# The last gate projection of the merge moves from behind the attention passes into the last two of them

## The diff under test

Gate unit 11 joins `ATT_GATES` (range 12 becomes 14): its two token tiles are now computed in iterations 18 and 19 of the pass loop. ScalarE copies the result out of PSUM in iteration 20 (`gate_out`, as for the other gates), and converts the next unit of the ring there, ahead of Ln. VectorE's conversion of that unit stands right behind the loop. All twelve sigmoids run from SBUF. TensorE's wait for the last sigmoids is gone.

```diff
@@ -1744,7 +1744,7 @@
-                 ... "m_out": 11, ...
+                 ... "m_out": 12, ...
@@ -1771,7 +1771,7 @@
-        ATT_GATES = {3 * (h // 2) + h % 2: (5 + h // 2, h % 2) for h in range(12)}
+        ATT_GATES = {3 * (h // 2) + h % 2: (5 + h // 2, h % 2) for h in range(14)}
@@ -1931,12 +1931,9 @@
                     gate_unit(f, 7, tile)
-            pe.wait_ge(*B["m_out"].at(10, l))
-            gate_unit(11, 7)
             pe.wait_ge(*B["y2_made"].at(0, l))
             turn(pe, B["y2_turned"], xn, 0, 6)
             pe.wait_ge(*B["y2_lo"].at(2, l))
-            pe.wait_ge(*B["sig_done"].at(2, l))
@@ -2048,14 +2045,10 @@
             for b in range(3):
-                for f in range(4 * b, min(4 * b + 4, 11)):
+                for f in range(4 * b, 4 * b + 4):
                     ins = nc.scalar.activation(G[f], G[f], ACT.Sigmoid)
-                if b == 2:
-                    act.wait_ge(unit_used, E0 * 3 + (CG[11] + 1))
-                    ins = nc.scalar.activation(G[11], PS[:, 7].rearrange("p (t n) -> p t n", t=2), ACT.Sigmoid)
                 ins.then_inc(*B["sig_done"].up)
             split_act(act, B["y2_turned"], B["y2_hi"], 0, 3, l)
-            conv_hi(act, CG[11] + RING, E0)
@@ -2228,6 +2221,8 @@
                 if done[1]:
                     conv_lo(dve, CG[done[0]] + RING, E0)
+            conv_lo(dve, CG[11] + RING, E0)
+
             dve.wait_ge(*B["den_ln"].at(0, l))
@@ -2265,7 +2260,6 @@
             split_dve(dve, B["y2_hi"], B["y2_lo"], 0, 3, l)
-            conv_lo(dve, CG[11] + RING, E0)
```

More of the change, by code:

```diff
@@ L1746, in bass_network @@
                  "cp_out": 1, "oc_mm": 1, "s2_mm": 20, "negmax2": 20, "exp2": 20, "p2_turned": 20, "pt2_out": 20, "pv2": 20,
-                 "ya_done": 1, "den_ln": 1, "lse_sub": 1, "lse_exp": 1, "m_out": 11, "y2_turned": 7, "y2_hi": 7,
+                 "ya_done": 1, "den_ln": 1, "lse_sub": 1, "lse_exp": 1, "m_out": 12, "y2_turned": 7, "y2_hi": 7,
                  "y2_lo": 7, "dil_mm": 1, "br_out": 3, "y2_made": 1}
```

## The program it belongs to

```python
def _token_mixing(n, w_in, cmp_pe, cmp_w1, cmp_w2, fox_bias, br_nsa, br_dil, br_fox, w_out, cos, sin):
    proj = n @ w_in
    nsa_q, nsa_kv, nsa_g, dil_qkv, fox_qkv, fox_f, merge_g = _split_cols(proj, IN_WIDTHS)
    ...
    y_a = _nsa_attention(...)         # 4 heads, selected and windowed keys: 8 passes, and compressed keys
    y_b = _dilated_attention(...)     # 6 heads, merged by their log-sum-exp: 6 passes
    y_c = _forgetting_attention(...)  # 6 heads: 6 passes
    g_a, g_b, g_c = jnp.split(jax.nn.sigmoid(merge_g), 3, axis=-1)    # merge_g: 3 * 1024 columns
    merged = g_a * (y_a @ br_nsa) + g_b * (y_b @ br_dil) + g_c * (y_c @ br_fox)
    return merged @ w_out
```

## Baseline

| | |
|---|---|
| median of 3 runs | 2171.27 us (2167.96 to 2171.84) |
| profiled execution: time; span of the trace | 2171.27 us; 2169.5 us |
| busy: TensorE, VectorE, ScalarE, GpSimd | 91%, 64%, 46%, 4% |
| mean granted TensorE clock | 0.943 of full |
| ScalarE conversion of a unit (L274), mean of 282 | 1.912 us |
| VectorE conversion of a unit (L280), mean of 282 | 2.294 us |
| ScalarE copy of a gate unit out of PSUM (L1987), 128x512 | 0.59 us |
| ScalarE table load | 1.28 us |

### Profiler output for the unedited kernel

How to read it: one execution, slowest core, us unless ns; L and a number is a source line. 1 busy time by engine, 2 the same in 40 slices (tenths; PEclk the granted TensorE clock), 3 DMA queues, 4 the chain that set the end, 5 groups by cost and what they waited for, 6 DMA issues and landing times.

```text
span 2169.5 us, 29868 instructions
## 1 busy us (share of the span) xinstructions
PE 1977.0 (91%) x12658; PEld 1761.2 (81%) x12658; DVE 1377.8 (64%) x1467; ACT 996.3 (46%) x1159; POOL 80.4 (4%) x105
## 2 busy tenths in 40 slices
PE   7888879999996899998898899999999969989998
PEld 3876768888885899897777789988998967778997
DVE  4878558999995677655335577757765443355544
ACT  3345347777773433343445433333335434445432
POOL 0220000000001000000000000000001000000000
PEclk9998979999997999998899999999999979989999
DMA  8555338999994577454222367746753532224554
GB/s 343 227 198 186 147 119 327 373 352 350 349 377 157 213 291 279 185 217 154 98 78 81 153 277 295 296 160 262 290 224 139 198 109 99 78 93 150 185 187 153
DMA packets 63878, 458.42 MB, mean 211 GB/s; under 512 B 7041, under 2 KB 7297, under 8 KB 8833
## 3 DMA queue, kind: packets, MB, share of 16 engines
q1 hardware_dynamic: 63744, 456.51, 55.2%
HBM read 455.43 MB, written 1.05 MB: 210 GB/s over the span
## 4 chain that ended last, share of the span: by engine, by line
issue 80%; PE 9%; DVE 5%; DMA 2%; ACT 2%; POOL 1%; DVEq 1%; POOLq 0%; ACTq 0%; SPq 0%
PE PS L353 2%; DMA ada<-in_ada 2%; PE PS L355 2%; PE PS L354 2%; DVE wlo L280 1%; DVE acc L326 1%; PE PS L1183 1%; POOL Z L485 1%; ACT whi L274 1%; DVE hlo L462 1%; PE PS L1247 0%; ACT Z L441 0%; PE PS L339 0%; PE PS L1259 0%; DVE sm L1690 0%
## 5 line engine op out<-in xcount | busy, mean ns | idle before, releaser
L280 DVE TENSOR_TENSOR wlo<-raw,whi 128x2048 fp32r<-128x2048 f32 x282 | 646.5, 2294 | 444.7 <-ACT whi L274 439.4
L274 ACT ACTIVATE whi<-raw 128x2048 fp32r<-128x2048 f32 x282 | 538.4, 1912 | 439.4 <-PE PS L355 370.0
L353 PE MATMUL PS<-whi,hhi 128*128 128x256 f32 (+1 forms) x1616 | 531.6, 329 | 37.2 <-DVE wlo L280 12.0
L355 PE MATMUL PS<-whi,hlo 128*128 128x256 f32 (+1 forms) x1616 | 519.6, 322 | 0.0
L354 PE MATMUL PS<-wlo,hhi 128*128 128x256 f32 (+1 forms) x1616 | 519.6, 322 | 0.0
L353 PEld LDWEIGHTS PS<-whi,hhi 128*128 128x128 f32 x1616 | 322.3, 199 | 62.8 <-DVE wlo L280 13.2
L353 PE MATMUL PS<-hhi,whi 128*128 128x256 f32 x1152 | 332.4, 289 | 23.7 <-DVE mod L348 23.7
L355 PEld LDWEIGHTS PS<-whi,hlo 128*128 128x128 f32 x1616 | 321.0, 199 | 18.9
L354 PEld LDWEIGHTS PS<-wlo,hhi 128*128 128x128 f32 x1616 | 322.1, 199 | 17.3
L354 PE MATMUL PS<-hlo,whi 128*128 128x256 f32 x1152 | 331.1, 287 | 0.0
L355 PE MATMUL PS<-hhi,wlo 128*128 128x256 f32 x1152 | 330.9, 287 | 0.0
(11 more groups left out here) (376 smaller groups left out, 1817.3 us busy)
## 6 DMA issues: line engine op xcount, KB each, us to landing
raw<-in_stream SPq DMA_DIRECT2D x285, 1024.0 KB, 4.9
ada<-in_ada SPq DMA_DIRECT2D x92, 1024.0 KB, 4.9
ada<-in_stream SPq DMA_DIRECT2D x48, 1024.0 KB, 4.9
raw<-in_ada SPq DMA_DIRECT2D x3, 1024.0 KB, 15.5
xs<-in_x SPq DMA_DIRECT2D x1, 1024.0 KB, 11.7
Z<-in_ada SPq DMA_DIRECT2D x1, 1024.0 KB, 19.4
Z<-in_ctx SPq DMA_DIRECT2D x1, 1024.0 KB, 12.1
masks<-in_masks SPq DMA_DIRECT2D x2, 512.0 KB, 9.6
```

The source lines that it names most:

```text
L274: nc.scalar.activation(whi[:, s], src, ACT.Copy).then_inc(hi_ready, 1)
L280: nc.vector.tensor_tensor(wlo[:, s], src, whi[:, s].bitcast(F32), ALU.subtract).then_inc(lo_ready, 1)
L353: nc.tensor.matmul(out_, ah, bh, start=start, stop=False, skip_group_check=check)
L355: return nc.tensor.matmul(out_, al, bh, start=False, stop=stop, skip_group_check=check)
```

## Timing with the edit

The edit cost 0.57% of the run time.

The changed kernel took 2182.56 us (median of 4 runs, 2180.8 to 2184.21) against 2170.32 us before (4 runs): ratio 1.0057, 95% interval 1.004 to 1.0075, so 12.2 us slower. The span of the profiled execution is 2178.6 us; VectorE's busy time (1377.8 to 1377.2 us) and ScalarE's (996.3 to 997.1 us) did not change, TensorE's fell a little (1977.0 to 1971.9 us). The work is the same; waits were added.

What follows compares the result with a forecast made beforehand. The prediction took the tail to be bound first by TensorE's attention passes, then by a serial ScalarE chain. 5.5 us of delay plus 1.5 us of clock made 7 us in each of two layers, 14 us: 2185 us, range 2179 to 2192.

Steps and rivals of the forecast that it cites:

- The chain bounds the tail: Tail behind the attention passes: the branch products wait for ScalarE's serial Ln, Exp, Sigmoid and hi split of y.
- The sum of the chain: ScalarE ahead of Ln: second-tile wait, tile copy, weight conversion and displaced last copy make 5.2 us; branch products move 5.5 us.
- VectorE's own conversion: VectorE behind the pass loop: its 2.29 us weight conversion holds the first log-sum-exp step some 0.3 us more.
- Nothing comes back from the removed work: Far side of the split: the conversions leaving there had not delayed the branch products, so their removal saves nothing.
- The clock, 1.5 us a layer: First branch products: they run slow after TensorE's idle time, estimated at 1.5 us for each layer, uncertain.
- The way to the other side: Passes 18 to 21: idle time and low clock there outweigh the longer ScalarE chain, giving 2166 us; chance of faster 0.06.
- The total: Whole kernel: 7 us more in each of two layers, 14 us, giving 2185 us; chance of slower 0.89.

## Afterwards

### Why the prediction was nearly right, and which terms were off

All times here count in us from the row maximum of pass 17 in the same layer, which lies just ahead of the change.

**The main cause.** The kernel is 12.2 us slower because ScalarE's serial chain behind the passes (Ln, Exp, twelve sigmoids, hi split of y), which sets when the branch products may start, begins 5.1 to 5.2 us later in each of two layers: 3.1 to 3.2 us because TensorE computes both tiles of the last gate ahead of the transposes of the last pass, and 1.8 us or more because a weight conversion now stands ahead of Ln. TensorE's longer idle time then makes the first branch product start at half clock, another 1.5 us a layer. Most of this is TensorE's part: with both tiles moved and nothing else, the kernel took 2179.71 us against 2167.95 us (the median of 20 more runs of the kernel before), 11.8 us more.

The parts do not simply add up. Up to the transposes of the merged result the whole change costs 6.8 to 7.1 us a layer, and TensorE's part alone 5.7 to 5.8 us. In the second layer the clock came back 32.6 us after the row maximum of pass 17 in both kernels, while the first branch product began at 27.3 us with TensorE's part alone and at 29.4 us with the whole change. The later start has less of its work in the slow stretch (3.2 us of it against 5.3 us). So, with the conversion put back behind the chain in the changed kernel, only 1.0 to 1.1 us a layer came back at the transposes of the merged result.

**The chain bounds the tail: right.** Four copies of 128x512 put ahead of Ln in the kernel before, with nothing else changed, moved the first branch product by 2.05 us, all that they cost, and the kernel took 2175.52 us against 2167.95 us; the rest of that difference is a low clock at the start of the product, 1.5 us a layer.

**The sum of the chain, 5.2 us at Ln and 5.5 us at the first branch product: right; its parts were not.** Measured were 5.2 and 5.1 us at the first table load, and 5.7 us in the first layer and 5.2 us in the second at the product. The prediction counted 2.0 us of waiting for the second tile, 0.6 us for its copy out of PSUM, 1.93 us for the conversion and 0.5 us for the last copy of the passes. These add up to 5.03 and not to the 5.2 that it wrote, so part of the agreement at the table load is luck. In fact TensorE's part alone, with no copy, moved the table load from 11.1 to 14.2 us, and with the copy, but the conversion left behind the chain, it stood at 14.4 us: the copy added 0.16 us. ScalarE was waiting for the transposes of pass 19, which stand behind the second tile, and did the copy in that time. The step that failed was to treat the gate's copy as a link of the chain (0.6 us against 0.16) and to end TensorE's part with the second tile; the true wait, up to the transposes, was longer by about as much, so the errors cancelled. A tile was also a little longer than the 2.8 us counted, 2.95 to 2.97 us. The conversion measured 1.8 us at the load, against the 1.93 us of its row; this term held. The Trainium skill says in "PSUM — Partial Sum Buffer", section "Engine vs sequencer instructions", that the queues of ScalarE and VectorE are strictly first in, first out; the trace agrees: the conversion, which no product needed for another 20 us and more, started at 1904.08 us and held the table load to 1906.00.

**VectorE's own conversion, counted as some 0.3 us: measured 0.4 us in the first layer and 0.1 us in the second.** From the first table load to the third it is 3.04 us before, and 3.48 and 3.15 us in the two layers after.

**The table loads.** They were there before and are there after, 1.28 us each, so they don't enter the difference. The Trainium skill, "ScalarE: Activation LUTs", section "What ACT_TABLE_LOAD costs", puts a switch at about 2.66 us, of which some 1.38 us is a drain; here the load that begins at 1906.00 us is followed by its activation at 1907.30, and the next load begins at 1907.53, so no such drain shows between them, and the sum goes by the trace's 1.28 us.

**Nothing comes back from the removed work: right.** The conversions had stood where ScalarE and VectorE waited for the product anyway (5.03 and 2.65 us idle). The kernel before, behind its conversions:

```profile
1917.46 2.48 DVE L2274 TENSOR_TENSOR Z<-PS,Z 128x512 f32<-128x512 f32 x4 [2.65 <-PE PS L355]
...
1917.52 1.92 ACT L274 ACTIVATE whi<-raw 128x2048 fp32r<-128x2048 f32 x1 [5.03 <-PE PS L355]
```

From the product to the transposes of the merged result it is 22.2 us before, and 22.2 to 22.3 us in the changed kernel once unused matmuls in TensorE's waits hold its clock up: removing the conversions there saved nothing.

**The clock, 1.5 us a layer: right, and the least certain term.** The end of the passes and the gate's first tile run at 1.00, where most of that stretch had run at 0.50 to 0.59. In exchange TensorE stands idle for 8.23 us (the prediction had 8.5), and the start of the first branch product fell from 1.00 to 0.50. From the product to the transposes of the merged result it takes 23.7 to 23.8 us instead of 22.2. Matmuls whose results are not used, put into both of TensorE's waits, left the product's start where it was and brought the transposes of the merged result 1.5 us forward (53.3 to 51.7 us in the second layer). With them only in the first wait nothing was gained: the last wait alone, now 4.36 us, was followed by low clock. The Trainium skill, "TensorE: Matmul & The Clock Gate", section "Why this matters for your kernels", advises to leave no long idle gaps between bursts of matmuls. The two runs agree with it: the clock fell behind a last wait of 4.36 us, and stayed at 1.00 where the unused matmuls left 0.53 us of it. But the cost is not the same everywhere: with TensorE's part alone the low clock cost 2.6 us a layer.

**The way to the other side: it didn't come about.** The prediction gave 2166 us if the idle time and the low clock inside the passes outweighed the chain. They are gone indeed, but they had cost TensorE, which was hardly the bound there: in the kernel before, ScalarE waited only 0.81 us for TensorE's last transposes, and then ran without a pause into its chain.

```profile
1898.08 0.49 ACT L2043 ACTIVATE ada<-PS 128x384 f32<-128x384 f32 x1 [0.81 <-PE PS L1913]
```

Even with only one tile moved, so that the idle time was filled and the chain moved least, the kernel took 2171.22 us against 2167.95 us (ratio 1.0008, 0.9998 to 1.0017): no gain. Its Ln started 1.1 to 1.2 us late, since the tile stands ahead of the scores of the last pass, and the product again met a low clock, so that the transposes of the merged result came about 2.7 us later in each layer.

**The total.** The two layers' shifts up to the transposes of the merged result are 7.1 and 6.8 us, 14.0 us together, as much as the predicted 14. The medians differ by 12.2 us, at an interval of 8.7 to 16.3 us (0.4% to 0.75% of 2170), so the two agree within what whole runs can tell. The profiled executions differ by 9.1 us in span: the two shifts make 14.0 us, and 4.5 us less were spent ahead of the first layer's row maximum of pass 17, where nothing was changed.

### What to carry to other kernels

Filling a gap on the busiest engine is worth nothing when the other engines' serial chain waits for what now stands behind the filling: look for the last result which that chain takes from the engine (here the transposes of the last pass), and put movable work behind it. On an engine that works in order, work without a deadline belongs behind the chain's last link, not ahead of its first, and work that falls into a wait costs next to nothing however it looks in a sum (here the copy, 0.6 us long, added 0.16). A longer wait can cost twice, once for itself and once for the clock of what follows it; and where the clock comes back at the same moment whatever starts late, as in the second layer here, part of a further delay falls into time that was slow anyway.

### What the runs showed of the hardware that was not expected

A small lengthening of an idle stretch switched the clock of what follows: in the kernel before, TensorE waited 2.81 us and the first branch product ran at 1.00; with four copies more on ScalarE it waited 4.31 us and the product began at 0.57 of full clock over 4 us, so that 2.05 us of added work cost 3.6 us. How long the idle stretch was doesn't tell it alone: in the kernel with only the first tile moved into the passes, the wait was 3.03 us and the clock fell 0.8 us into the product, and in the kernel before, 1.87 us of idle time inside the passes was followed by some 7 us at 0.50 to 0.59. Work done earlier can lengthen a later wait: a clock held at 1.00 shortened the transposes of y, ahead of the product, from 2.82 to 1.53 us and lengthened the wait behind them by 1.3 us, after which the clock was low again.
